# Expert choice: token and middle tiles transposed on VectorE in 32x32 blocks instead of on TensorE

**Profiler page.** How to read it: one execution, slowest core, us unless ns; L and a number is a source line. 1 busy time by engine, 2 the same in 40 slices (tenths; PEclk the granted TensorE clock), 3 DMA queues, 4 the chain that set the end, 5 groups by cost and what they waited for, 6 DMA issues and landing times. The chain is left out here.

```text
span 4396.9 us, 65132 instructions
## 1 busy us (share of the span) xinstructions
PE 4222.6 (96%) x25176; PEld 2345.8 (53%) x25177; DVE 1547.7 (35%) x2837; ACT 1087.2 (25%) x1863; POOL 277.4 (6%) x326
## 2 busy tenths in 40 slices
PE   9999999998999899989997999999999997999998
PEld 6555446777445688854554444444444454444443
DVE  4564564443432322233856110101556444111013
ACT  1364223444210011111653000000356331000002
POOL 0000002222000011010000000000000000000000
PEclk9999999999999899999998999999999998999999
DMA  2301155332422499950124788888411245888886
GB/s 87 155 24 32 38 212 140 90 92 63 136 101 77 168 382 366 350 210 20 39 79 176 254 320 308 324 307 319 154 34 38 73 172 187 320 308 323 308 320 244
DMA packets 411748, 807.84 MB, mean 184 GB/s; under 512 B 140945, under 2 KB 276113, under 8 KB 378641
## 3 DMA queue, kind: packets, MB, share of 16 engines
q1 hardware_dynamic: 382496, 704.01, 45.9%
q0 software_dynamic: 16848, 61.35, 4.7%
q10 hardware_dynamic: 12192, 39.46, 2.2%
HBM read 682.77 MB, written 121.63 MB: 183 GB/s over the span
## 5 line engine op out<-in xcount | busy, mean ns | idle before, releaser
L3181 PE MATMUL ec0e_pg<-ec_wg,ec0e_xT 128*128 128x512 f32 x1024 | 442.1, 593 | 1.6 <-ACT ec0e_xT L3261 1.6
L3181 PE MATMUL ec1e_pg<-ec_wg,ec1e_xT 128*128 128x512 f32 x1024 | 442.2, 593 | 1.6 <-ACT ec1e_xT L3261 1.6
L3181 PEld LDWEIGHTS ec0e_pg<-ec_wg,ec0e_xT 128*128 128x128 f32 x1024 | 194.8, 190 | 245.9 <-issue 245.9
L3181 PEld LDWEIGHTS ec1e_pg<-ec_wg,ec1e_xT 128*128 128x128 f32 x1024 | 194.8, 190 | 245.9 <-issue 245.9
L3209 PE MATMUL ec1e_py<-late_wd,ec1e_hidT 128*128 128x512 f32 x512 | 226.2, 595 | 3.6 <-ACT ec1e_hidT L3237 3.6
L3209 PE MATMUL ec0e_py<-late_wd,ec0e_hidT 128*128 128x512 f32 x512 | 226.2, 595 | 3.6 <-ACT ec0e_hidT L3237 3.6
L3538 PE MATMUL lrui_pA<-lrui_xT,lrui_w 128*128 128x512 f32 x512 | 221.3, 593 | 1.4 <-DVE lrui_xT L3691 1.4
L785 PE MATMUL front_pz<-h_h_all,h_w 128*128 128x512 f32 x480 | 209.5, 594 | 3.2 <-PEq L91 3.2
L3232 ACT ACTIVATE ec0e_sg<-ec0e_pg 128x512 f32<-128x512 f32 x32 | 19.1, 597 | 591.7 <-PE ec0e_pg L3181 591.7
L3232 ACT ACTIVATE ec1e_sg<-ec1e_pg 128x512 f32<-128x512 f32 x32 | 19.1, 598 | 591.2 <-PE ec1e_pg L3181 591.2
L3538 PEld LDWEIGHTS lrui_pA<-lrui_xT,lrui_w 128*128 128x128 f32 x512 | 97.4, 190 | 124.0 <-issue 124.0
(11 more groups left out here) (692 smaller groups left out, 6521.5 us busy)
## 6 DMA issues: line engine op xcount, KB each, us to landing
ec_wg<-in_moe_w_gate_up_dram SPq DMA_DIRECT2D x256, 1024.0 KB, 6.5
late_wd<-in_moe_w_down_dram SPq DMA_DIRECT2D x256, 512.0 KB, 4.5
moe_wb<-in_w_dram SPq DMA_DIRECT2D x32, 1024.0 KB, 12.1
h_h_all<-in_w_dram SPq DMA_DIRECT2D x32, 1024.0 KB, 13.1
yb<-mlaa_zero SPq DMA_DIRECT2D x1, 16384.0 KB, 43.1
moe_w2b<-in_w_dram SPq DMA_DIRECT2D x16, 1024.0 KB, 12.7
mixed_mixT<-in_w_dram SPq DMA_DIRECT2D x16, 1024.0 KB, 11.9
yb<-ahead_rows ACTq DMA_DIRECT2D x32, 512.0 KB, 7.3
```

What stands on the lines that cost most here:

```text
L3181: return nc.tensor.matmul(pg[:, b, :], xT[:, k, :], wg[:, k, b * HALF:(b + 1) * HALF], start=k == 0, stop=k == KD - 1)
```

**Old kernel.**

- time, median of 3 runs (lowest to highest): 4397.13 us (4396.46 to 4398.40)
- span of the profiled execution: 4396.9 us
- PE busy (share of the span): 4222.6 us (96%)
- DVE busy: 1547.7 us (35%)
- ACT busy: 1087.2 us (25%)
- gate/up matmuls, `ec0` and `ec1`: 442.1 and 442.2 us
- down matmuls, `ec0` and `ec1`: 226.2 and 226.2 us

**Computes.**

```python
def expert_choice_moe(x, w_router, w_gate_up, w_down):
    B, S, _ = x.shape
    cap = CAPACITY_FACTOR * S // N_EXPERTS_2          # 2 * 1024 // 16 = 128 tokens
    aff = jax.nn.softmax((x @ w_router).astype(jnp.float32), axis=-1)
    gates, idx = lax.top_k(jnp.swapaxes(aff, 1, 2), cap)
    bi = jnp.arange(B)[:, None, None]
    xs = x[bi, idx]
    g, u = jnp.split(jnp.einsum('becd,edf->becf', xs, w_gate_up), 2, axis=-1)
    out = jnp.einsum('becf,efd->becd', jax.nn.silu(g) * u, w_down) * gates[..., None].astype(x.dtype)
    return jnp.zeros_like(x).at[bi, idx].add(out)
```

**Patch.** TensorE no longer makes the transposes inside the loop (the first expert's `xg` is still turned there). VectorE turns both tiles from SBUF to SBUF, without PSUM: each instruction transposes four 32x32 blocks of one group of 32 partitions into another group of 32 partitions, 16 instructions for half a tile of 128x1024. The copies of ScalarE and VectorE out of PSUM are gone. The second halves of four k-steps, not two, run at the end of the gate/up matmuls. VectorE turns the first half of the next `xg` ahead of the first product of the current expert, and the second half behind the second product.

```diff
-    LAST, R, FIRST, MIDDLE = E2 - 1, NT + 1, 4, 5
+    LAST, R, FIRST, MIDDLE, TAIL = E2 - 1, NT + 1, 4, 5, 4
...
-                        G.hold(x_psum, i * 2 + (u + 2))
+                        G.hold(x_taken, i * 2 + (u + 2))
                         gather(v)
...
-                    E.hold(hT_a, last(e))
-                    E.hold(hT_v, last(e))
+                    E.hold(hid_ready, last(e, 2))
...
-                        if k < KD - 2:
+                        if k < KD - TAIL:
                             quarter(k, 1)
                             quarter(k, 3).then_inc(g_used, 1)
                     m.then_inc(half_psum, 1)
-                    for k in (KD - 2, KD - 1):
+                    for k in range(KD - TAIL, KD):
                         quarter(k, 1)
                         quarter(k, 3).then_inc(g_used, 1)
-                    turn_hid(0)
-
-                    if more:
-                        E.hold(x_in, e * 16 + 32)
-                        turn_x()
+
                     E.hold(y_ready, last(e))
                     for k in range(KD):
-                        if k == 2:
-                            turn_hid(1)
                         E.hold(wd_in[k], now(e, 16))
                         if k == 0:
-                            E.hold(hT_a, now(e))
+                            E.hold(hT_first, now(e))
                         if k == KD // 2:
-                            E.hold(hT_v, now(e))
+                            E.hold(hT_last, now(e))
...
-                def keep_hid(e):
-                    A.hold(h_psum, now(e, 2, 1))
-                    A.hold(d_used, last(e, KD))
-                    nc.scalar.copy(hidT[:, 0:4, :], pg[:, 0, :].rearrange("p (k t) -> p k t", k=4)).then_inc(hT_a, 1)
...
-                def keep_x():
-                    nc.vector.tensor_copy(xT[:, :, :], pt[:, :].rearrange("p (k t) -> p k t", k=KD)).then_inc(x_ready, 1)
+                def turn(dst, src, half):
+                    blocks = src[:, half * HALF:(half + 1) * HALF].rearrange("p (k q c) -> p k q c", q=4, c=32)
+                    for g in range(4):
+                        for q in range(4):
+                            m = nc.vector.transpose(dst[32 * q:32 * q + 32, 4 * half:4 * half + 4, 32 * g:32 * g + 32], blocks[32 * g:32 * g + 32, :, q, :])
+                    return m
+
+                def turn_x(e, half):
+                    if half:
+                        V.hold(g_used, now(e, KD))
+                        turn(xT, xg, half).then_inc(x_ready, 1)
+                        V.hold(x_ready, now(e + 1))
+                        dve.sem_inc(x_taken, 1)
+                    else:
+                        V.hold(x_in, e * 16 + 32)
+                        V.hold(g_used, now(e, KD, KD - TAIL))
+                        turn(xT, xg, half)
 
                 def gated(e, half):
                     V.hold(silu, now(e, 2, half + 1))
-                    V.hold(h_psum, last(e, 2, half + 1))
                     cols = slice(half * HALF, (half + 1) * HALF)
                     nc.vector.tensor_tensor(hid[:, cols], sg[:, cols], pg[:, 2 + half, :], ALU.mult).then_inc(hid_ready, 1)
-
-                def keep_hid(e):
-                    V.hold(h_psum, now(e, 2, 2))
+                    V.hold(hid_ready, now(e, 2, half + 1))
                     V.hold(d_used, last(e, KD))
-                    nc.vector.tensor_copy(hidT[:, 4:8, :], pg[:, 2, :].rearrange("p (k t) -> p k t", k=4)).then_inc(hT_v, 1)
+                    turn(hidT, hid, half).then_inc(hT_last if half else hT_first, 1)
...
                     V.loop(e, 0)
+                    turn_x(e, 0)
                     for half in range(2):
                         gated(e, half)
-
-                    V.hold(g_used, now(e, KD))
-                    V.hold(x_psum, now(e + 1))
-                    keep_x()
-                    keep_hid(e)
+                    turn_x(e, 1)
```

More of the change, by code:

```diff
@@ L3077, in choice_phase @@
         py = ph.ps("py", [P, D])
-        names = "ic_ready x_first x_late x_psum x_ready g_used half_psum silu hid_ready h_psum hT_a hT_v d_used y_ready sent added".split()
-        (ic_ready, x_first, x_late, x_psum, x_ready, g_used, half_psum, silu, hid_ready, h_psum, hT_a, hT_v, d_used, y_ready, sent,
-         added) = [ph.sem(n) for n in names]
+        names = "ic_ready x_first x_late x_taken x_ready g_used half_psum silu hid_ready hT_first hT_last d_used y_ready sent added warmed".split()
+        (ic_ready, x_first, x_late, x_taken, x_ready, g_used, half_psum, silu, hid_ready, hT_first, hT_last, d_used, y_ready, sent,
+         added, warmed) = [ph.sem(n) for n in names]
         names = "rows_in old_in at_ready at_f sum_done nm_ready sq_done ms_ready root o_ready rows_ready fix_ready fix_out".split()
@@ L3131, in _ @@
                 pool.wait_ge(ic_ready, E2 + 1)
-                pool.wait_ge(x_psum, E2)
+                pool.wait_ge(x_taken, E2)
                 gather(1)
@@ L3149, in _ @@
             def _(pe):
-                E.open(half_psum, x_psum)
-                E.open(h_psum, n=2)
+                E.open(half_psum)
                 E.open(g_used, d_used, n=KD)
[L3154 to L3157, removed]
                 stay_awake(nc, pg[:, 0, 0:P], ident, 6)
@@ L3163, in _, with one_expert @@
                         t = nc.tensor.transpose(pt[:, k * P:(k + 1) * P], xg[:, k * P:(k + 1) * P], ident[:, :])
-                    t.then_inc(x_psum if h else x_first, 1)
+                    t.then_inc(x_taken if h else x_first, 1)
                 pe.wait_ge(x_late, 1)
[L3166 to L3174, removed]
+                def one_expert(e):
                     E.hold(x_ready, now(e))
-                    E.hold(hT_a, last(e))
-                    E.hold(hT_v, last(e))
+                    E.hold(hid_ready, last(e, 2))
                     def quarter(k, b):
@@ L3212, in _ @@
                 with pe.Fori(0, LAST) as e:
-                    one_expert(e, True)
-                one_expert(LAST, False)
+                    one_expert(e)
+                one_expert(LAST)
                 if not end:
@@ L3219, in _ @@
             def _(act):
-                A.open(hT_a)
+                A.open(warmed)
                 A.open(silu, n=2)
                 def top(e):
-                    nc.scalar.activation(warm[:, :], ident[:, 0:1], ACT.Silu)
+                    A.hold(warmed, last(e))
+                    nc.scalar.activation(warm[:, :], ident[:, 0:1], ACT.Silu).then_inc(warmed, 1)
                 def silu_half(e, half):
@@ L3252, in squares @@
                     else:
-                        act.wait_ge(x_psum, E2 + 1)
+                        act.wait_ge(x_taken, E2 + 1)
                     nc.scalar.activation(xg[:, :], tile(t), ACT.Square, bias=small[:, t, 1:2], accum_out=small[:, t, 2:3]).then_inc(sq_done, 1)
@@ L3258, in roots @@
                     nc.scalar.activation(small[:, t, 4:5], small[:, t, 3:4], ACT.Sqrt).then_inc(root, 1)
-                act.wait_ge(x_psum, 2)
+                act.wait_ge(x_taken, 2)
                 nc.scalar.copy(xT[:, 4:KD, :], pt[:, HALF:D].rearrange("p (k t) -> p k t", k=4)).then_inc(x_late, 1)
@@ L3277, in _ @@
                 silu_half(LAST, 1)
-                keep_hid(LAST)
                 for t in range(MIDDLE):
@@ L3297, in _ @@
             def _(dve):
-                V.open(hT_v, x_ready, y_ready)
+                V.open(hT_first, hT_last, x_ready, x_taken, y_ready)
                 V.open(hid_ready, n=2)
```

**Predicted.** TensorE was taken to bound both expert phases; 2.1 us saved an expert less 0.6 us of wait leaves 1.5 us, about 46 us in all, giving 4351 us, range 4328 to 4405.

**Outcome.** The edit cost 4.1% of the run time.

The changed kernel takes 4582.12 us (median of 4 runs, 4574.47 to 4585.31) against 4397.76 us before: the ratio is 1.0413, 95% interval 1.0401 to 1.0426. It is 184 us slower, and it was forecast 46 us faster.

The account below looks back on a forecast made before the run.

Parts of the forecast that it names:

- The transposes on TensorE: Between gate/up and down matmuls and inside the down matmuls: removing transposes and a wait saves 2.1 us an expert, about 65 us.
- the best case: Whole kernel: the most the change can give, about 65 us saved over both expert phases, ending at 4331 us.
- The price of a transpose: On VectorE: 134 ns of data plus a mostly hidden fixed part, 0.2 to 0.29 us; about 3.3 us per half tile.
- The gather lands 21.5 us into the expert: Next tokens' gather, issued 13.7 us in, lands 7.8 us later; if 1 us earlier, TensorE's wait is 0.5 us.
- the prediction's own sum: VectorE's line before the down matmuls: gather 21.5, x done 24.8, product 25.6, hidT 29.0 us; TensorE waits about 1.5 us.
- The strongest way to end slower: VectorE transposes don't overlap, 4.6 us a half; TensorE waits about 4 us an expert, about 4450 us; any slower outcome 0.20.
- the hidden case: VectorE transposes back to back: the fixed part mostly hidden, so about 3.3 us expected for the 16 of half a tile.
- The last expert: Last expert of each phase: the 2.1 us saving counted only partly there, fully in the other 15 experts.

**Why the prediction was wrong.**

The main cause of the 184 us: in each expert of the loop but the first, TensorE waits between the gate/up and the down matmuls (5.5 us in the mean of the second phase's loop) and then runs the first part of the down matmuls at a lower clock, because the gather of the next tokens lands 21 us into the expert and VectorE then has 11 us of work in line before `hidT` is there (5.05 us for half of the next x, 0.69 us for the product, 5.05 us for half of hid), while TensorE has only 6.5 us left of the gate/up matmuls. In the second phase's loop the waits come to 77 us and the lower clock to 31 us, against 29 us that the transposes taken off TensorE save, 80 us more in all; the first phase's loop is 87 us longer. Two runs show it from both sides. With the same transposes and only the next x moved behind hid, the wait is 0.38 us and the kernel takes 4375.1 us; with VectorE's order left alone and only the gather issued ahead of the scatter, the wait is 0.38 us and the kernel takes 4366.0 us. Both are faster than the kernel before (4395.4 us beside them). The four-step tail of the gate/up matmuls, which came with the change, was not tried by itself; it stands in both of these faster kernels.

- *The transposes on TensorE: "All of it lies on TensorE's path and goes: 2.1 us an expert".* Right. An expert without waits takes 41.44 us against 43.37, 1.93 us less. (As the best case it named 4331 us; 65 us below 4397 is 4332, and nothing hangs on that.)
- *The price of a transpose: "0.2 to 0.29 us, and 3.2 to 4.6 us for the 16 of half a tile. I expect about 3.3 us."* This is the step that failed. A VectorE transpose of 128 elements per partition takes 303 ns, the next one starts 0.316 us after it, and half a tile takes 5.05 us. The step took the fixed part, read off a one-element operation at 153 ns, to be mostly hidden from one instruction to the next. With x turned in instructions of 256 elements, each took 436 ns and sixteen took 7.18 us: by the two sizes 170 ns of each instruction are fixed, and none of it is hidden. The Trainium skill, "VectorE: DVE Perf Modes", section "The three transpose paths", gives 311 ns for a VectorE transpose of 128x128 in bf16. The trace's 303 ns, for 32 partitions of 128 elements in float32, is another shape and type and lies 8 ns below that. The half tile's price stands twice in the line ahead of the down matmuls, once for x and once for hid, so an error of 1.75 us in it became 3.5 us of wait.
- *The gather lands 21.5 us into the expert, or 1 us earlier because few weight loads run just then.* The first was right: in one expert of the loop it was issued 13.4 us in and landed 21.1 us in. The second was not: the median time to land was 7.8 us before and 7.9 us after. With 5.05 us a half in the prediction's own sum, x is done 26.55 us in (21.5 + 5.05), the product 0.8 us later, at 27.35, and `hidT` at 32.4; the gate/up matmuls end at 27.5, so the wait comes out at 4.9 us. In that expert 4.76 us was measured. The picture was right, and the size of one term turned its sign: 4.9 us of wait for the 2.1 us saved are 2.8 us lost an expert, by estimate 85 us in 30 loop experts. That is not yet half of the 184 us; most of the rest is the clock, waits of up to 7.4 us, and the last experts.
- *What the prediction left out: the clock.* It counted a wait as its own length. After 4.76 us of idle TensorE the granted clock is 0.50, 1.2 GHz, for the first 2.57 us of the down matmuls, and these take 16.01 us and not 13.97. Over the second phase's loop that is 31 us on top of 77 us of waits. With matmuls whose result nobody reads put into the wait, `hidT` came no earlier, the clock stayed at 1.00 in most experts and the kernel took 4526.0 us, 56 us less than without them. The Trainium skill, "TensorE: Matmul & The Clock Gate", section "HAM oscillation — how this bites in real kernels", tells of the same in a kernel that waits for DMA: the wait in every tile sends the clock back, so that every tile starts cold, that is at the lower clock. The trace agrees, with the clock at 0.50 behind the wait.
- *The strongest way to end slower: transposes that do not overlap, 4.6 us a half, about 4 us of wait an expert, about 4450 us.* That is the way it went, with 5.05 us a half and 5.5 us of wait in the mean of the second phase's loop (77.0 us over 14 experts), and the clock made it worse. It was named and given too small a chance: the row at hand, 153 ns for one element and about 134 ns of data, adds up to 0.287 us, and the measured 0.303 us lies beside that and not beside the hidden case.
- *The last expert* was taken for a partial gain. There VectorE's hid transposes stand among the normalisation of the layer's end, and the second phase's end is 7 us longer (66.8 us against 59.55). It is as long, 67.0 us, with the gather issued early, where an expert of the loop gains 1.55 us, as forecast, and the whole only 29 us of the 46 forecast.

**What to carry to other kernels.**

Before work moves to an idle engine, add up what stands in line on that engine from its last release (here a gather) to what the busy engine waits for, at the sum of fixed and data time of each instruction; an idle share of 65% said nothing of that line. Work for the next turn of a loop should not stand ahead of the product that this turn waits for, or its input has to be fetched early enough that its place costs nothing: either one turned a loss of 184 us into a gain of 20 to 29 us. A wait of a few microseconds on TensorE can cost more than its length (here 4.76 us of wait cost 6.8 us), so look at the granted clock behind it.

**What the runs showed of the hardware.**

- VectorE transposes of independent blocks did not hide their fixed cost back to back: 303 ns for 128 elements and 436 ns for 256, with starts 0.316 and 0.449 us apart.
- About 10 us of VectorE transposes beside 13.81 us of down matmuls did not slow these: with the gather early, 32 passes took 13.81 us from start to start of the next group at a granted clock of 1.00, 0.43 us a pass as in the gate/up matmuls.
